# A two-block transformer step on one core: earlier and finer input pieces, decay levels inside projections, a last sum by halves, and moved splits

## The diff under test

The input comes in four quarters of 128 rows by 512 features and the first chunk's weights in four pieces, each with its own semaphore, high copy and low subtraction. The first gain arrives as one row, which TensorE spreads over the partitions. The first projection takes its pieces in the order feature half, then token tile, and the small mixer loads are issued ahead of the chunks of `gqk`. Levels 0 to 3 are called inside the projections `fk` and `fv`. The last token tile's last sum runs column half by column half, with two squares, and the output leaves in four transfers. VectorE's splits stand at other places in the attention, in the seams and around the experts, and the five ranking matmuls take rounded operands.

```diff
-            sp.dma_start(x[:, 0, :], a["x"][0, 0:P, :]).then_inc(x_landed[0], 16)
-            load(0, columns(w_in, 0, OFF["gg"]))
-            sp.dma_start(x[:, 1, :], a["x"][0, P:S, :]).then_inc(x_landed[1], 16)
+            def x_quarter(i):
+                t, half = turn_part("mix", i)
+                c = slice(512 * half, 512 * half + 512)
+                sp.dma_start(x[:, t, c], a["x"][0, t * P:t * P + P, c]).then_inc(x_landed[i], 16)
+
+            x_quarter(0)
+            for k in range(4):
+                sp.dma_start(raw[:, 0, 512 * k:512 * k + 512],
+                             w_in[k * P:k * P + P, OFF["gg"]:OFF["gg"] + 512]).then_inc(first_landed[k], 16)
+            x_quarter(1)
             load(1, columns(w_in, 4, OFF["gg"]))
-            projection("gqk")
+            x_quarter(2)
+            x_quarter(3)
 
...
-            for name in PROJ[2:6]:
+            for name in PROJ[1:6]:
                 projection(name)
...
             for t in range(NT):
-                sp.wait_ge(resid_done, 9 * NT + t + 1)
-                sp.dma_start(out[0, t * P:t * P + P, :], x[:, t, :]).then_inc(out_landed, 16)
-            sp.wait_ge(out_landed, 16 * NT)
+                for half in range(2):
+                    c = slice(512 * half, 512 * half + 512)
+                    sp.wait_ge(out_ready, 2 * t + half + 1)
+                    sp.dma_start(out[0, t * P:t * P + P, c], x[:, t, c]).then_inc(out_landed, 16)
+            sp.wait_ge(out_landed, 16 * 2 * NT)
...
+                def last_tile(n, g):
+
+                    par = (gu0 + g) % 2
+                    for half in range(2):
+                        for f in range(2):
+                            c = slice(1024 * f + 512 * half, 1024 * f + 512 * half + 512)
+                            hh, hl = (h[:, par, f, P:2 * P] for h in (h_hi, h_lo))
+                            pe.matmul(psum[:, 6 + half, :], hh, w_hi[:, n % SPLIT, c], start=False, stop=False, skip_group_check=True)
+                            pe.matmul(psum[:, 6 + half, :], hh, w_lo[:, n % SPLIT, c], start=False, stop=False, skip_group_check=True)
+                            last = pe.matmul(psum[:, 6 + half, :], hl, w_hi[:, n % SPLIT, c], start=False, stop=f == 1,
+                                             skip_group_check=True)
+                        last.then_inc(last_half if half == 0 else weights_used, 1)
...
+            def spread_gain(half):
+
+                pe.matmul(psum[:, 6 + half, :], ident[0:1, 0:1].to_broadcast([1, P]),
+                          gain[0:1, 0, 512 * half:512 * half + 512], start=True, stop=True).then_inc(gain_spread, 1)
+
+            def first_projection():
+                for half in range(2):
+                    for t in range(NT):
+                        pe.wait_ge(turn_lo, TURN_BASE["mix"] + 2 * half + t + 1)
+                        if (half, t) == (1, 0):
+                            weights(1)
+                        for k in range(4):
+                            if (half, t) == (0, 0):
+                                if k < 2:
+                                    pe.wait_ge(first_lo, k + 1)
+                                else:
+                                    pe.wait_ge(lo_v_done if k == 2 else lo_p_done, 1)
+                            c = slice(512 * k, 512 * k + 512)
+                            last = products(psum[:, t, :], x_hi[:, t, 4 * half + k, :], x_lo[:, t, 4 * half + k, :],
+                                            w_hi[:, half, c], w_lo[:, half, c], half == 0 and k == 0, half == 1 and k == 3)
+                            if (t, half, k) == (0, 1, 3):
+                                last.then_inc(proj_t0, 1)
+                            if (half, t, k) == (0, 0, 1):
+                                turn_at("mix", 1)
+                            if half == 0 and t == 1 and k % 2 == 1:
+                                turn_at("mix", 2 + k // 2)
+                        if t == 1:
+                            last.then_inc(weights_used, 1)
+
+            pe.wait_ge(ident_landed, 16)
+            pe.wait_ge(gain_landed[0], 16)
+            spread_gain(0)
+            turn_at("mix", 0)
+            spread_gain(1)
+            first_projection()
...
-            level(0)
-            level(1)
-            projection("fk")
-            level(2)
-            level(3)
-            projection("fv")
+            projection("fk", None, None, None, {(0, 1): lambda: level(0), (1, 1): lambda: level(1)})
+            projection("fv", None, None, None, {(0, 1): lambda: level(2), (1, 1): lambda: level(3)})
...
+                act.wait_ge(last_half, 1)
+                act.wait_ge(squared, squares[0])
+                act.activation(junk[:, 0:512], psum[:, 6, :], ACT.Square, accum_out=half_sum[:, :]).then_inc(half_squared, 1)
                 act.wait_ge(weights_used, last + 1)
-                square(name, 1, psum[:, 6:8, :].rearrange("p b c -> p (b c)"))
+                square(name, 1, psum[:, 7, :], junk[:, 512:1024])
...
+            act.dma_start(ident, a["consts"][:, 0:P]).then_inc(ident_landed, 16)
+            act.dma_start(gain[0:1, 0, :], gain_row("mix").unsqueeze(0)).then_inc(gain_landed[0], 16)
+            gains[0] = 1
+            act.dma_start(const[:, P:C_TRI], a["consts"][:, P:C_TRI]).then_inc(const_landed, 16)
+            first_parts((0, 1))
             take_turn("mix", 0)
+            first_parts((2, 3))
             take_turn("mix", 1)
+            ahead[0] = 1
             split_through(1)
             take_turn("mix", 2)
...
             decay(1)
             take_projection("fq")
             decay(2)
+            split_through(PROJ_CHUNK["fk"] + 2)
             decay(3)
             take_projection("fk")
             decay(4)
+            split_through(PROJ_CHUNK["fv"] + 2)
             take_projection("fv")
             decay(5)
...
             def take_projection(name):
                 j, n = PROJ_AT[name], PROJ_CHUNK[name]
-                split_through(n + (1 if name in EVICT_FIRST else 3))
+                split_through(n + (SPLIT_AHEAD[name] if name in SPLIT_AHEAD else 3))
                 if name == "gg":
                     return
                 dve.wait_ge(weights_used, n + 2)
@@ -1940,8 +2020,6 @@
                 for c0, c1, dst, scale in outlets(name, 1):
                     last = dve.tensor_scalar(dst, psum[:, proj_bank(name, 1), c0:c1], scale, None, ALU.mult)
                 last.then_inc(proj_out1, 1)
-                if name in EVICT_FIRST:
-                    split_through(n + 3)
 
...
+                        if k == pairs - 2:
+                            split_through(START["diff_out"] + 1)
...
+                    if name == "na" and n == units - 2:
+                        split_through(START["na_out"] + 1)
...
+                    split_through(START["mix_out"] + 1)
...
             def plain_seam(total, following):
                 last, i = START[total] + dict(PHASES)[total] - 1, NORM_AT[following]
-                split_through(last + 1)
...
+                    if t == 0:
+                        split_through(last + 1)
...
-                split_through(last + 1)
...
+                split_through(last + 1)
...
                         split_through(last + 2)
                 take_turn(following, 2)
+                split_through(last + 3)
                 take_turn(following, 3)
                 dve.wait_ge(turn_src, TURN_BASE[following] + 4)
                 for t in range(NT):
-                    if t == 1:
-                        split_through(last + 3)
                     for half in range(2):
...
+            def last_residual():
+
+                i = NORM_AT["ffn2_1_p"]
+                dve.wait_ge(gain_landed[i % 2], 16 * (i // 2 + 1))
                 for t in range(NT):
-                    if t == 0:
-                        dve.wait_ge(sum_t0, SUM_AT[total] + 1)
-                    else:
...
-                            take_turn(following, 0)
-                            take_turn(following, 1)
-                            split_through(last + 2)
-                        link(gained(t, 1))
...
+                            dve.wait_ge(squared, NT * i + t + 1)
+                        gained = dve.tensor_tensor(y[:, t, c], psum[:, 4 + 2 * t + half, :], gain[:, i % 2, c], ALU.mult)
+                    link(gained)
+                    dve.wait_ge(rstd_ready, NT * i + t + 1)
+                    for half in range(2):
+                        c = slice(512 * half, 512 * half + 512)
+                        dve.scalar_tensor_tensor(x[:, t, c], y[:, t, c], rstd[:, i, t:t + 1], x[:, t, c],
+                                                 ALU.mult, ALU.add).then_inc(out_ready, 1)
...
+            def first_input(i):
+                t, half = turn_part("mix", i)
+                c = slice(512 * half, 512 * half + 512)
+                dve.wait_ge(x_landed[i], 16)
+                dve.wait_ge(gain_spread, half + 1)
```

(118 more changed lines are left out.)

19 lines of the change are left out of this document (8 added, 11 removed).

## The program it belongs to

```python
def first_block(x, mem, ...):                    # x: 1 x 256 x 1024, float32
    mem_n = rms_norm(mem, mem_norm)
    h = x + hybrid_mixer(rms_norm(x, mix_norm), w_in, ...)
    h = h + memory_cross_attention(rms_norm(h, cross_norm), mem_n, ...)
    h = h + hierarchical_moe(rms_norm(h, moe_norm), ...)     # 16 experts, 4 groups, top 2
    return rms_norm(h, final_norm)

def hybrid_mixer(h, w_in, ...):
    fq, fk, fv, ff, gq, gk, gv, gg, ga = split(h @ w_in)     # 1024 x 3096
    fox = rms_norm(forgetting_attention(fq, fk, fv, ff + b_forget), fox_out_gain)
    log_a = log_sigmoid(ga @ w_alpha_up + b_alpha) / 16
    gla = gla_chunked(gq, gk, gv, log_a)         # decay between every pair of positions of a chunk
    gla = rms_norm(gla, gla_out_gain) * silu(gg)
    return concatenate([fox, gla]) @ w_out

def second_block(x, ...):
    for i in range(2):                           # i = 0: diff attention, i = 1: neighborhood
        h = h + 0.5 * rms_norm(swiglu(rms_norm(h, g[0]), ffn1...), g[1])
        h = h + rms_norm(attention_i(rms_norm(h, g[2])), g[3])
        h = h + 0.5 * rms_norm(swiglu(rms_norm(h, g[4]), ffn2...), g[5])
    return h
```

## The kernel as it stood

| | us |
|---|---|
| time, median of 3 runs (lowest to highest) | 1617.08 (1613.09 to 1619.17) |
| the profiled execution's own time | 1612.27 |
| span of its profile | 1610.5 |
| TensorE matmul busy | 1516.6 (94%) |
| VectorE busy | 904.7 (56%) |
| ScalarE busy | 798.7 (50%) |
| GpSimd busy | 914.7 (57%) |
| TensorE share of the chain that ended last | 82% |

### Its profile

How to read it: one execution, slowest core, us unless ns; L and a number is a source line. 1 busy time by engine, 2 the same in 40 slices (tenths; PEclk the granted TensorE clock), 3 DMA queues, 4 the chain that set the end, 5 groups by cost and what they waited for, 6 DMA issues and landing times.

```text
span 1610.5 us, 20889 instructions
## 1 busy us (share of the span) xinstructions
PE 1516.6 (94%) x7242; PEld 1231.0 (76%) x7242; DVE 904.7 (56%) x1043; ACT 798.7 (50%) x911; POOL 914.7 (57%) x438
## 2 busy tenths in 40 slices
PE   6988987999999989999989999999999998999998
PEld 4776776777777768888767788887888777878886
DVE  4574667777778753335666733356333675773333
ACT  4542444776767654434446544444444444454443
POOL 4445523998999845555523555555555561265553
PEclk9989997999999999999999999999999999999999
DMA  9631434999999955554632665556555463255540
GB/s 327 215 119 53 135 118 139 320 358 337 329 332 360 335 170 192 185 195 159 218 126 72 236 212 182 194 171 209 183 185 186 151 235 105 67 173 192 182 157 27
DMA packets 186088, 315.71 MB, mean 196 GB/s; under 512 B 14480, under 2 KB 105248, under 8 KB 185888
## 3 DMA queue, kind: packets, MB, share of 16 engines
q1 hardware_dynamic: 180064, 301.21, 54.7%
q10 hardware_dynamic: 5952, 13.52, 2.3%
HBM read 313.65 MB, written 1.05 MB: 195 GB/s over the span
## 4 chain that ended last, share of the span: by engine, by line
PE 82%; DVE 9%; ACT 4%; issue 3%; POOL 2%; DMA 0%; ACTq 0%; SPq 0%; DVEq 0%; POOLq 0%
PE psum L568 18%; PE psum L570 17%; PE psum L569 17%; PE psum L789 5%; PE psum L791 5%; PE psum L790 5%; ACT sb_w_hi L1467 2%; PE psum L926 2%; DVE sb_w_lo L1896 2%; PE psum L928 2%; PE psum L927 2%; PE psum L1157 1%; PE psum L776 1%; POOL sb_w_lo L2693 1%; PE psum L614 1%
## 5 line engine op out<-in xcount | busy, mean ns | idle before, releaser
L2693 POOL TENSOR_TENSOR sb_w_lo<-sb_raw,sb_w_hi 128x768 fp32r<-128x768 f32 (+1 forms) x274 | 804.1, 2949 | 565.3 <-ACT sb_w_hi L1467 565.0
L1896 DVE TENSOR_TENSOR sb_w_lo<-sb_raw,sb_w_hi 128x1280 fp32r<-128x1280 f32 (+1 forms) x284 | 500.9, 1765 | 351.5 <-ACT sb_w_hi L1467 349.7
L1467 ACT ACTIVATE sb_w_hi<-sb_raw 128x2048 fp32r<-128x2048 f32 x284 | 543.4, 1914 | 264.2 <-PE psum L570 124.9
L568 PE MATMUL psum<-sb_w_hi,sb_x_hi 128*128 128x512 f32 x1344 | 539.3, 401 | 15.8 <-DVE sb_w_lo L1896 5.9
L570 PE MATMUL psum<-sb_w_hi,sb_x_lo 128*128 128x512 f32 x1344 | 527.6, 393 | 0.0
L569 PE MATMUL psum<-sb_w_lo,sb_x_hi 128*128 128x512 f32 x1344 | 526.8, 392 | 0.0
L568 PEld LDWEIGHTS psum<-sb_w_hi,sb_x_hi 128*128 128x128 f32 x1344 | 254.3, 189 | 77.6 <-issue 16.5
L570 PEld LDWEIGHTS psum<-sb_w_hi,sb_x_lo 128*128 128x128 f32 x1344 | 254.1, 189 | 55.2
L569 PEld LDWEIGHTS psum<-sb_w_lo,sb_x_hi 128*128 128x128 f32 x1344 | 254.8, 190 | 49.1
L789 PE MATMUL psum<-sb_w_hi,sb_h_r 128*128 128x512 f32 x352 | 137.9, 392 | 0.4
L791 PE MATMUL psum<-sb_w_hi,sb_h_r 128*128 128x512 f32 x352 | 137.1, 389 | 0.0
(11 more groups left out here) (308 smaller groups left out, 1401.7 us busy)
## 6 DMA issues: line engine op xcount, KB each, us to landing
sb_raw<-ffn_wg SPq DMA_DIRECT2D x88, 512.0 KB, 3.7
sb_raw<-ffn_wu SPq DMA_DIRECT2D x88, 512.0 KB, 4.7
sb_raw<-ffn_wd SPq DMA_DIRECT2D x88, 512.0 KB, 4.2
sb_raw<-w_expert_gate SPq DMA_DIRECT2D x64, 512.0 KB, 3.9
sb_raw<-w_expert_up SPq DMA_DIRECT2D x64, 512.0 KB, 4.9
sb_raw<-w_expert_down SPq DMA_DIRECT2D x64, 512.0 KB, 4.4
sb_raw<-w_in SPq DMA_DIRECT2D x24, 512.0 KB, 11.4
sb_raw<-diff_w_in SPq DMA_DIRECT2D x24, 512.0 KB, 4.7
```

The costliest lines, as they stand in the source:

```text
L568: pe.matmul(bank, xh, wh, start=first, stop=False)
L1467: act.activation(w_hi[:, n % SPLIT, :], raw[:, n % RAW, :], ACT.Copy).then_inc(hi_done, 1)
L1896: dve.tensor_tensor(w_lo[:, n % SPLIT, 0:lo_cut(n)], raw[:, n % RAW, 0:lo_cut(n)], w_hi[:, n % SPLIT, 0:lo_cut(n)].bitcast(F32), ALU.subtr ...
L2693: pool.tensor_tensor(w_lo[:, n % SPLIT, lo_cut(n):CHUNK], raw[:, n % RAW, lo_cut(n):CHUNK], w_hi[:, n % SPLIT, lo_cut(n):CHUNK].bitcast(F3 ...
```

## Timing with the edit

The edit saved 1.3% of the run time.

The kernel after took 1594.88 us (median of 4 runs, 1593.58 to 1596.12) against 1615.82 us of the kernel before on the same chip (4 runs): a ratio of 0.9869, with a 95% interval of 0.9847 to 0.9891, or 21 us less. The span of the profiled execution went from 1610.5 to 1594.3 us. TensorE's busy time hardly moved (1516.6 to 1516.3 us): what went is time in which it waited.

What follows compares the result with a forecast made beforehand. TensorE was taken to bound the kernel, busy 1516.6 of 1610.5 us, with about 94 us idle. Start 6, levels 6, seams and attentions 4 and end 1.2 sum to about 17 us: 1617 becomes 1600 us, range 1588 to 1610.

Steps and rivals of the forecast that it cites:

- the start: Start of the kernel: smaller first transfers, one gain row and piecewise splits let products begin near 9 us, not 14.78; 6 us.
- the levels: First levels: products inside the projections fill TensorE's waits of 4.5 and 2.6 us and the clock need not fall; 6 us.
- the moved splits: Seams and attentions: moving VectorE's splits ahead of the gained input earns perhaps 4 us, less any split now late.
- the end: After the last product: with halves, half of square, gains and update runs under products, last transfer half as large; 1.2 us.
- one group, 4.0 us for the gained input of the seams: One kind of seam: TensorE waits 4.0 us for the gained input, with splits ahead of it on VectorE.
- the clock for one stage: First two levels: granted clock averages 0.90 there, and need not fall once products fill the waits; within the levels' 6 us.
- the small mixer loads, issued sooner, would help: Start: the small mixer loads come sooner, and the small product had waited 2.1 us; within the start's 6 us.
- VectorE's chain was nearly as long and would give part back: Level stage: VectorE's own chain of level work is nearly as long, so part is given back, leaving 6 us.
- The strongest way to a slower kernel: Nearly every seam: later splits and waiting levels hold TensorE, early gains are lost, 1620 us; slower by over 0.5%: 0.03.

## Review

### Why the prediction was right in its number and wrong in its reasons

**The outcome.** I forecast 17 us off, to 1600 us, and a time between 1588 and 1610; 21 us went, to 1594.88 us. Direction and range held. The reasons did not: of the four terms of the sum, the start (6 us) and the levels (6 us) cost time, the moved splits (4 us) were all of the gain, and only the end (1.2 us) came as forecast. That the total came out near is luck: I had 13 us for everything but the splits, and it cost 7; I had 4 us for the splits, and they gave 28.

**The main cause is where the splits of the weights stand in the lists of VectorE and GpSimd.** With these splits moved alone the kernel took 1585.35 us, 28.3 us less than before (ratio 0.9825, 0.9808 to 0.9841). With everything else of the change and the splits as they were it took 1621.03 us, 7 us more than before (ratio 1.0044, 1.0029 to 1.0060). 28.3 less 7.1 is 21.2 us, as measured for the whole change: the two parts make it up. Each engine works its list in order, and a low part of 1280 columns takes VectorE 1.49 us alone and up to 3.2 us beside one on GpSimd; where one stood ahead of a short operation that TensorE was waiting for, it was added to TensorE's wait. The Trainium skill states the rule in "PSUM — Partial Sum Buffer", section "Engine vs sequencer instructions": the queues of ScalarE, VectorE and GpSimd are strict first in, first out. The trace agrees: in the attention at 840 us VectorE's two low parts took 4.50 us from 838.80 us, and only at 843.23 us, with no idle time between, did it begin the maxima that the attention's next step needed. TensorE waited 4.0 us there, and the longest wait of that group is 1.6 us with the splits elsewhere. At the seam near 910 us the way is longer: a VectorE split of 1.48 us between the residual updates of the two token tiles, and a GpSimd split of 2.56 us ahead of the norm's factor, each came before a short step of the chain that TensorE waited 1.9 us for. No run moves VectorE's splits without GpSimd's, so their shares are open.

**The splits, forecast at 4 us, gave 28.3.** This term was mis-sized sevenfold, and TensorE's waits in the kernel before had the rows to size it. I took one group, 4.0 us for the gained input of the seams. Beside it stood 5.8 us ahead of the first hidden turn of three feed-forward stages (gone after), 2.9 us behind the experts (gone), 9.1 and 6.4 us in the attentions (5.2 and 4.4 with the splits alone). These and the seams' own (4.0 to 1.4) sum to 17 us of idle time (5.8 + 2.9 + 3.9 + 2.0 + 2.6). On top can come TensorE's clock: behind waits of 4.0, 1.9 and 2.9 us the granted clock averaged 0.83 over 10 us, that is 1.7 us lost each time, and 1.00 at those places once the waits were gone. I had counted the clock for one stage and not for these. The mean clock of the whole runs points the same way: 0.988 to 0.990 in the three quickest executions with the splits moved, all near the median, for a median of 0.982 before. That is some 11 us of 1600, an estimate, and with the 17 us it makes the 28. The traced execution, at 1590.85 us the slowest of the four, had 0.985 and shows 21 us less, 18 of them idle time. By place, the splits of the seams alone gave 10.0 us and those of the projections and attentions alone 7.4 us; the other 10.9 us, at the experts' entry and exit or from the parts acting together, are not parted.

**The start, forecast to earn 6 us, was behind by the time of the small product.** The first product did start 4.7 us sooner (10.11 for 14.78 us). The step that failed is that the small mixer loads, issued sooner, would help. They were not what the small product waited for: VectorE's list has the low parts of the next two chunks ahead of the small weights, and these chunks were now issued behind nine small loads, so ScalarE waited for their bytes until 23.4 and 28.7 us. The wait ahead of the small product grew from 2.1 to 8.6 us, and it started 2.3 us later than before. The granted clock over the first 60 us was 0.91 for 0.97. With the two chunks issued first again it started at 28.47 instead of 34.61 us, 3.8 us sooner than before the change, so the finer first pieces did earn part of their 6 us. In the trace the kernel stayed 6.3 us ahead of the whole change to its last matmul; its median was 1591.14 us, ratio 0.9857 (0.9831 to 0.9883), which alone can't be told from 0.9869.

**The levels, forecast to earn 6 us, cost as much in the trace.** Filling the waits of 4.5 and 2.6 us ahead of the first two levels with products did remove them. But the chain of level work on VectorE and ScalarE sets this stage. Three low parts now stood inside that chain, each with an idle 3.2 us on VectorE for ScalarE's copy, and TensorE, having used up its products, waited later, 2.7 us ahead of a level at 115 us and 3.2 us behind it at 119 us. VectorE's timeline after, two of the three:

```profile
92.39 1.49 DVE L1976 TENSOR_TENSOR sb_w_lo<-sb_raw,sb_w_hi 128x1280 fp32r<-128x1280 f32 x1 [3.17 <-ACT sb_w_hi L1531]
...
110.08 1.49 DVE L1976 TENSOR_TENSOR sb_w_lo<-sb_raw,sb_w_hi 128x1280 fp32r<-128x1280 f32 x1 [3.17 <-ACT sb_w_hi L1531]
```

The stage took 51.3 us for 45.4, 4.7 us more of VectorE's busy time among it, and ended in a stretch at half clock:

```profile
120.00:130.30 10.30, 8.78 (x36) 6.54 (x34) 8.17 (x12) 3.00 (x3) 1.81 (x1) 0.50 0.53 204
```

With the levels between the projections again the stage took 45.1 us and that trace was 6.5 us ahead at its last matmul; the median was 1591.24 us, ratio 0.9864 (0.9847 to 0.9882). So the loss is shown for the stage, in every trace with the levels inside the projections, and is not clear of noise in the time of the kernel. The forecast had said that VectorE's chain was nearly as long and would give part back. It gave back all of it and more.

**The end, forecast at 1.2 us, gave 1.3.** From the last matmul to the end of the span it was 7.2 us before and 5.9 us after, by the halved square (1.02 to 0.60 us) and the gains taken off the chain.

**What the sum had no term for.** In the experts the kernel after fell back by 4.9 us, from 3.0 us late at 285 us to 7.9 us late at 568 us. That loss came with a slower pattern of low parts on VectorE, which is told below; no run shows what sets it off. The five ranking matmuls on rounded operands earned about 1 us: from the first of them to the next product it was 3.94 us before and 2.88 us after. No run has them alone.

**The other side.** The strongest way to a slower kernel was to be later splits and levels that hold TensorE at nearly every seam, at 1620 us. The levels and the start did hold it, but not at the seams: those went the other way. That the kernel without the moved splits took 1621.03 us is no bearing-out of this rival, as it has no later splits.

### What to carry to other kernels

Go through the whole list of the busiest engine's waits and ask of each what stands in the releaser's list just ahead of the releasing operation: bulk work that nobody waits for yet belongs behind the short operation that somebody does. Follow that chain over every engine in it: a split on GpSimd ahead of a norm can cost as much as one on VectorE. Count with each wait that a stretch at half clock may follow it. Putting work into another engine's wait only helps if the chain that set the wait gets no longer; and when a total comes out right, undo the parts one by one before believing the sum.

### What the runs showed of the hardware that was not expected

**VectorE and GpSimd settle into one of two patterns.** In the first experts both make low parts of each chunk, VectorE 1408 columns and GpSimd 640. Before, from the windows table, 285 to 330 us:

```profile
285.00:330.00 45.00, 45.00 (x196) 35.03 (x195) 34.55 (x20) 32.50 (x21) 45.00 (x16) 1.00 0.95 344
```

and after:

```profile
285.00:330.00 45.00, 43.87 (x193) 34.40 (x191) 45.00 (x22) 30.90 (x19) 27.29 (x15) 1.00 0.94 332
```

Before, GpSimd is busy for all of the 45 us and VectorE for 34.6; after, it is the other way round. VectorE's 16 low parts took 32.0 us before and 41.3 us after, with the same columns. A pair in VectorE's slow pattern:

```profile
377.84 1.57 POOL L2759 TENSOR_TENSOR sb_w_lo<-sb_raw,sb_w_hi 128x640 fp32r<-128x640 f32 x1 [1.84 <-ACT sb_w_hi L1531]
378.00 5.80 DVE L1976 TENSOR_TENSOR sb_w_lo<-sb_raw,sb_w_hi 128x1408 fp32r<-128x1408 f32 x2
```

GpSimd starts 0.16 us ahead and keeps its time, and VectorE takes 2.9 us for each. In this pattern TensorE waits more for VectorE in the experts. TensorE's waits of before and of after:

```profile
PE psum L912 <- DVE sb_fb L2267: 3.0, 1, 3.0
```

```profile
PE psum L946 <- DVE sb_fb L2313: 4.8, 5, 2.6
```

From 285 to 568 us the kernel after lost 4.9 us against the kernel before. The four profiles with the new start and ranking matmuls show the pattern and lose 3.5 to 5.0 us in the experts; the four without them have neither the pattern nor a loss over 0.3 us. Which part brings it about was not tried. The Trainium skill states in "SBUF — State Buffer", section "Who interferes with whom", that VectorE and GpSimd share a pair of ports as an exclusive lock. By that rule whoever starts first keeps its time and the other waits. The trace agrees: a low part of 1408 columns takes VectorE 1.62 us alone (at 271.09 us of the kernel before), and with the 1.41 us for which GpSimd's 1.57 us still ran beside it that makes 3.0 us, for the 2.9 us measured.

**A short wait can be followed by a clock dip, and need not be.** Behind a wait of 1.9 us that ends at 913 us of the kernel before, the granted clock averaged 0.83 over a stretch of 10 us; with that wait gone it was 1.00. Two more waits of 1.9 us in front of the same kind of work, at 1105 and 1434 us, had a clock of 1.00 behind them. In three traces with these three waits the clock fell behind five of the nine. Until then I had taken only the long stops of the start and of the level stage to cost clock.
